# A hybrid decoder block: raw x projected without the row factor in the first chunks, and the last expert group done by column quarters

## The chip, the cores and the metric

The kernel runs on one core of one Trainium2 chip. The metric is the device time of one execution in microseconds (us), lower being better: 1638.94 us before, the median of 3 runs (1638.53 to 1638.99).

## What is computed

The block works on x of 256 tokens by 2048 channels, in float32. Cut to what the change touches:

```python
xn = rmsnorm(h, mix_norm_g)            # x * rsqrt(mean(x*x) + EPS) * g
proj = xn @ w_in                       # 2048 x 9728
... sliding-window attention (first 1536 columns: q, k, v), gated recurrence, branch gates
h = h + merged @ w_out
hn = rmsnorm(h, moe_norm_g)
for each of 32 experts e, on the tokens routed to it (top 2 of one group):
    hb = silu(xb @ w1[e]) * (xb @ w3[e])
    y = hb @ w2[e]                     # 512 x 2048
h = h + the weighted rows of y, added back to their tokens
return rmsnorm(h, final_norm_g)
```

The factor of rmsnorm is one number per token (a row of x), so it can be applied to x or to a product of x.

## The kernel before

Tokens lie in two blocks of 128 rows (TB = 2), channels in 16 blocks of 128 (KD). A float32 product is made of three matmuls: each operand is split into a high part (rounded to fp32r by ScalarE) and a low part (the rest, by VectorE), and `project` (L892) issues high by high, high by low and low by high (L897 to L899). The weights come in units of 4 channel blocks by 512 columns (1 MB): SyncE loads one into `w_raw`, ScalarE makes `w_hi` (`split_hi`, L627), VectorE makes `w_lo` (`split_lo`, L1283), TensorE runs 24 matmuls of 512 columns on it. Four units are in flight (UNITS); a load waits until the unit four earlier is used. Each engine's program is written out by hand and runs in its own order; semaphores tie the engines together.

The head. Units 0 to 11 (N_PRO) are the attention columns, three chunks of 512 columns with four units each. Ahead of them SyncE loads x in two row blocks (L468), the gain `mix_norm_g` spread over 128 partitions (L469), the identity (L470) and the first units (L476). ScalarE takes the mean square of row block 0 (L638), VectorE that of row block 1 (L1275) and then the factor by Newton steps (`rstd`, L1257). VectorE multiplies x by factor and gain into `gates` in four products (L1281), TensorE transposes these (L873), ScalarE and VectorE make act_hi (L645) and act_lo (L1292) from the transposes, and unit 0 starts when the first quarter of both is there (L908). ScalarE copies each finished chunk out of PSUM (L656). Between these the lower bounds of the recurrence are worked out (L1295 to L1313) and transposed by TensorE behind unit 2 (L912). Eight recurrence heads of eight units each, the branch and output projections, the router and then the expert stage follow.

The expert stage runs in 8 groups of 4 experts, in a hardware loop (L1128). Each expert needs six loads of 2 MB (two of w1, two of w3, two of w2), through a ring of eight slots; SyncE issues a load when the slot is used (L537). In a group TensorE gathers the routed rows (L1136), and for each expert multiplies by w1 and w3 (L1164), transposes the hidden rows (L1173) and multiplies by w2 (L1184): 32-row strips of the array work on four column blocks of 512 side by side. ScalarE and VectorE copy the four strips into `yg` (L830, L1596). Behind the fourth expert 8 matmuls of 512 columns return the rows to their tokens (L1196), and VectorE adds them to `resid` (L1602).

The tail. Behind the last group all engines read how many experts overflowed (L1625 for VectorE) and branch over the code for them; this run has none. ScalarE squares row block 0 (L856), VectorE row block 1 (L1649), VectorE makes the factor and scales the rows in four pieces of 1024 columns (L1655), each stored by a transfer of 512 KB (L561).

## Time and profile before

| what | us |
|---|---|
| median of 3 runs | 1638.94 |
| the profiled execution | 1638.18 |
| its span, first to last instruction | 1636.3 |
| TensorE busy (matmuls) | 1243.7 (76%) |
| VectorE busy | 574.3 (35%) |
| ScalarE busy | 372.9 (23%) |

Engines are PE (TensorE matmul), PEld (its weight loads), DVE (VectorE), ACT (ScalarE), POOL (GpSimd) and SP (SyncE); SPq and ACTq are the instructions that issue transfers. Units are us unless marked ns. A matmul's duration in the rows includes its way through the array, so in a stream the spacing is shorter than the duration. A float32 matmul that is not fp32r shows as two records. PEclk is the granted TensorE clock as a share of 2.4 GHz: 1.0 or 0.5, anything between being a stretch with both; in the first microseconds, ahead of the first change that the profile records, it reads 1.00. Releasers are inferred from semaphore events.

### The profile page before, as it was taken

Reading aid. Unit: us, or ns where it says so; the run is one execution under the profiler, and the core shown is the slowest. Engines: PE = TensorE matmul, PEld = TensorE weight load, DVE = VectorE, ACT = ScalarE, POOL = GpSimd, SP = SyncE. Lnnn points to the kernel's source line nnn. Section 1 sums busy time; section 2 is a strip of 40 time slices with the busy share of each in tenths; the row PEclk is TensorE's granted clock in tenths of the full one; section 3 lists DMA queues with packets and bytes.
Section 4 is the critical chain, followed back from the end, with each engine's and each line's share of the span. In section 5 each row is a group of like instructions: output and inputs, shape, how many; then the busy total and the mean of one; then the engine's idle time right before and its main releaser. Section 6 shows DMA issues by size and latency. Waiting matters only on the chain.

```text
span 1636.3 us, 22600 instructions
## 1 busy us (share of the span) xinstructions
PE 1243.7 (76%) x9374; PEld 845.6 (52%) x9374; DVE 574.3 (35%) x970; ACT 372.9 (23%) x516; POOL 15.3 (1%) x49
## 2 busy tenths in 40 slices
PE   4999999999999999875755755755756756647644
PEld 4888888888888888742422422422422423314321
DVE  6447767677676655400200200201102002002004
ACT  4343444434444335310100100100100100000100
POOL 0000000000001000000000000000000000000000
PEclk9999999999999999997978977978987878889877
DMA  6565555555556577899999999999999999999994
GB/s 229 196 189 155 169 166 169 167 157 178 155 180 180 188 269 271 334 395 424 427 427 424 429 425 428 427 424 428 425 426 427 425 427 427 425 427 425 427 427 192
DMA packets 150208, 527.25 MB, mean 322 GB/s; under 512 B 11137, under 2 KB 76945, under 8 KB 116497
## 3 DMA queue, kind: packets, MB, share of 16 engines
q1 hardware_dynamic: 145136, 524.09, 81.5%
q10 hardware_dynamic: 5024, 2.49, 0.5%
q8 instruction: 34, 0.56, 0.1%
q14 instruction: 14, 0.11, 0.0%
HBM read 524.46 MB, written 2.10 MB: 322 GB/s over the span
## 4 chain that ended last, share of the span: by engine, by line
PE 52%; DMA 44%; DVE 2%; issue 1%; SPq 0%; ACT 0%; DVEq 0%; ACTq 0%
DMA wslot<-in_w 44%; PE pair L897 12%; PE pair L899 12%; PE pair L898 12%; PE pair L1164 7%; PE pair L1184 2%; PE four L1136 1%; PE four L1196 1%; PE four L979 1%; DMA norm_g<-in_mix_norm_g 1%; SPq L508 0%; PE four L949 0%; PE four L983 0%; PE four L967 0%; PE four L873 0%
## 5 line engine op out<-in xcount | busy, mean ns | idle before, releaser
L1164 PE MATMUL pair<-wslot,gates 128*32 128x256 f32 x4096 | 322.4, 484 | 260.6 <-DMA wslot<-in_w 260.6
L1164 PEld LDWEIGHTS pair<-wslot,gates 128*32 128x32 f32 x4096 | 175.4, 138 | 412.3 <-issue 373.0
L1286 DVE TENSOR_TENSOR w_lo<-wslot,w_hi 128x2048 fp32r<-128x2048 f32 x108 | 246.4, 2288 | 69.0 <-ACT w_hi L630 68.2
L897 PE MATMUL pair<-w_hi,act_hi 128*128 128x512 f32 x672 | 267.4, 398 | 0.0
L899 PE MATMUL pair<-w_hi,act_lo 128*128 128x512 f32 x672 | 262.6, 391 | 0.0
L898 PE MATMUL pair<-w_lo,act_hi 128*128 128x512 f32 x672 | 262.2, 390 | 0.0
L630 ACT ACTIVATE w_hi<-wslot 128x2048 fp32r<-128x2048 f32 x108 | 206.5, 1913 | 171.5 <-DMA wslot<-in_w_in 85.4
L1592 DVE SCALAR_TENSOR_TENSOR qa<-qa,pair 128x128 f32<-128x128 f32 x32 | 9.2, 288 | 612.2 <-ACT qa L825 612.2
L1184 PE MATMUL pair<-wslot,qa 128*32 128x512 f32 x1024 | 123.3, 611 | 34.0 <-ACT qa L827 19.3
L897 PEld LDWEIGHTS pair<-w_hi,act_hi 128*128 128x128 f32 x672 | 126.7, 189 | 27.2 <-issue 2.7
L899 PEld LDWEIGHTS pair<-w_hi,act_lo 128*128 128x128 f32 x672 | 126.6, 188 | 27.3
L898 PEld LDWEIGHTS pair<-w_lo,act_hi 128*128 128x128 f32 x672 | 126.8, 189 | 25.0
L825 ACT ACTIVATE qa<-pair 128x128 f32<-128x128 f32 x32 | 8.9, 277 | 519.9 <-PE pair L1164 519.9
L1596 DVE COPY gates<-pair 32x512 f32<-32x512 f32 x64 | 44.2, 691 | 172.6 <-PE pair L1184 171.7
L1184 PEld LDWEIGHTS pair<-wslot,qa 128*32 128x32 f32 x1024 | 32.3, 111 | 102.0 <-issue 66.4
L897 PE MATMUL pair<-w_hi,o_hi 128*128 128x512 f32 x192 | 75.5, 393 | 0.0
L898 PE MATMUL pair<-w_lo,o_hi 128*128 128x512 f32 x192 | 74.7, 389 | 0.0
L1136 PE MATMUL four<-qa,gates 128*128 128x128 f32 x512 | 62.8, 282 | 12.1 <-DVE qa L1563 12.1
L830 ACT ACTIVATE gates<-pair 32x512 f32<-32x512 f32 x64 | 37.5, 586 | 150.0 <-PE pair L1184 149.3
L1136 PEld LDWEIGHTS four<-qa,gates 128*128 128x128 f32 x512 | 59.8, 196 | 21.3 <-DVE resid L1602 17.4
L1196 PE MATMUL four<-gates,qa 128*128 128x512 f32 x128 | 56.8, 597 | 13.0 <-DVE gates L1596 13.0
L816 ACT ACTIVATE gates<-four 128x512 f32<-128x512 f32 x32 | 19.1, 597 | 142.9 <-PE four L1136 142.9
(213 smaller groups left out, 828.1 us busy)
## 6 DMA issues: line engine op xcount, KB each, us to landing
wslot<-in_w SPq DMA_DIRECT2D x192, 2048.0 KB, 32.2
wslot<-in_w_in SPq DMA_DIRECT2D x44, 1024.0 KB, 5.0
wslot<-in_w_in SPq DMA_DIRECT2D x128, 256.0 KB, 3.6
wslot<-in_w_out SPq DMA_DIRECT2D x16, 1024.0 KB, 5.0
wslot<-in_w_br_attn SPq DMA_DIRECT2D x8, 1024.0 KB, 5.0
wslot<-in_w_br_hgrn SPq DMA_DIRECT2D x8, 1024.0 KB, 5.0
resid<-in_x SPq DMA_DIRECT2D x4, 1024.0 KB, 7.6
result<-resid SPq DMA_DIRECT2D x4, 512.0 KB, 2.8
```

The lines of the kernel that those rows point to most:

```text
L630: nc.scalar.activation(w_hi[u % UNITS][:, :, :], w_raw[:, u % UNITS], ACT.Copy).then_inc(hi_ready, 1)
L816: nc.scalar.activation(xg[:, 4 * j:4 * j + 4, :], four[:, j, :].rearrange("p (k n) -> p k n", n=P), ACT.Copy).then_inc(xg_copied, 1)
L830: nc.scalar.activation(yg[q * SL:(q + 1) * SL, c * CH:(c + 1) * CH], yp[c * SL:(c + 1) * SL, :], ACT.Copy).then_inc(yg_act, 1)
L897: nc.tensor.matmul(dst[:, b, :], xh, wh, start=(k == first), stop=False)
L898: nc.tensor.matmul(dst[:, b, :], xh, wl, start=False, stop=False)
L899: last = nc.tensor.matmul(dst[:, b, :], xl, wh, start=False, stop=(k == end - 1))
L1136: last = nc.tensor.matmul(flat4[:, k * P:(k + 1) * P], hn_k[:, b, k * P:(k + 1) * P], ghs[:, b, :], start=(b == 0), stop=(b == TB - 1))
L1164: last = nc.tensor.matmul(hp[c * SL:(c + 1) * SL, 0:2 * P], xg[:, kk, q * SL:(q + 1) * SL], wslot[:, at:other + 1:other - at, k * CH + c * ...
L1184: last = nc.tensor.matmul(yp[c * SL:(c + 1) * SL, :], ghT[:, k * SL:(k + 1) * SL], slot_w2(at)[:, k % 2, c * CH:(c + 1) * CH], start=(k == ...
L1196: nc.tensor.matmul(four[:, c, :], swT[:, b * P:(b + 1) * P], yg[:, c * CH:(c + 1) * CH], start=True, stop=True).then_inc(back_ready, 1)
L1286: nc.vector.tensor_tensor(w_lo[u % UNITS][:, :, :], w_raw[:, u % UNITS], w_hi[u % UNITS][:, :, :].bitcast(F32), ALU.subtract)\
L1596: nc.vector.tensor_copy(yg[q * SL:(q + 1) * SL, c * CH:(c + 1) * CH], yp[c * SL:(c + 1) * SL, :])\
```

## The change

In the head, the projections of the three attention chunks (units 0 to 11) take x times the gain, without the row factor, as raw_hi and raw_lo, which lie where `gates` will be later. x is loaded in four blocks of 512 columns, between the weight units; unit 0 comes in two halves, the big part of the constants behind unit 3. The gain is loaded as 16 rows of 128 and transposed by TensorE, so that ScalarE and VectorE apply it as a per-partition factor while they split the transposes of x. The transposes of the next x block stand in the middle of units 0 to 2. Both mean squares go to ScalarE behind unit 3's split, the factor to VectorE, and ScalarE applies it when it copies a finished chunk out of PSUM. For the recurrence heads act_hi and act_lo are built beside units 6 to 13: raw_hi plus raw_lo, times the factor spread by a matmul with ones, split again.

In the tail, the last group is taken out of the loop and written out. Its last expert's w2 comes as four loads of 512 columns, each used by 16 matmuls (32 records) of 128 columns. Behind each quarter the copies, the two return matmuls, the additions and ScalarE's squares of those columns follow, into eight partial sums; the overflow count is read ahead of the group. The factor comes from a sum over the partial sums, and the scaling is done in six pieces.

Context lines and eight columns of indentation are left out, as are declarations and counts that only follow from the rest:

```diff
--- before
+++ after
...
@@ -432,6 +461,12 @@
+def last_w2(c):
+    return wslot[:, slot_of(GX * LOADS - 2 + c // 2), :].rearrange("p (a k n) -> p a k n", a=2, k=4)[:, c % 2]
+def last_bank(c):
+    return pair[1 - c // 2][:, (c // 2 + c + 1) % 2, 0:P]
...
@@ -460,22 +495,31 @@
+out_parts = [(0, slice(0, CH)), (0, slice(CH, 2 * CH)), (0, slice(2 * CH, D)),
+             (1, slice(0, 2 * CH)), (1, slice(2 * CH, 3 * CH)), (1, slice(3 * CH, D))]
...
-    for b in range(TB):
-        sp.dma_start(resid[:, b, :], x[0, b * P:(b + 1) * P, :]).then_inc(x_in[b], 16)
-    sp.dma_start(norm_g[:, :], mix_norm_g[0:1, :].to_broadcast([P, D])).then_inc(g_in, 16)
+    x_cols = x[0].rearrange("(b p) n -> p b n", p=P)
+    half = KU // 2
...
+        if n < 4:
+            sp.dma_start(resid[:, :, n * CH:(n + 1) * CH], x_cols[:, :, n * CH:(n + 1) * CH]).then_inc(xg_in[n], 16)
+        if n == 0:
+            for h, there in enumerate((first_in, unit_in[0])):
+                sp.dma_start(w_raw[:, 0, h * half:(h + 1) * half], w_in_k[:, h * half:(h + 1) * half, 0:CH])\
+                    .then_inc(there, 16)
+            continue
...
-        if n == 1:
+        if n == UNITS - 1:
...
@@ -540,11 +584,16 @@
-    for j in range(GX * LOADS - SLOTS):
+    for j in range(GX * LOADS - SLOTS - 2):
...
+    for c in range(NC):
+        j = GX * LOADS - SLOTS - 2 + c // 2
+        sp.wait_ge(quarter_used, (NE - GX) * 4 + (4 * (j // LOADS) + (1, 1, 2, 2, 3, 4)[j % LOADS]))
+        sp.dma_start(last_w2(c), w2_k[NE - 1][:, :, c * CH:(c + 1) * CH])\
+            .then_inc(last_in[c // 2] if c % 2 else loaded[slot_of(GX * LOADS - 2 + c // 2)], 16)
...
-    sp.wait_ge(quarter_used, 4 * NE)
+    sp.wait_ge(y_chunk, NC)
...
@@ -629,38 +677,59 @@
+    act.dma_start(g_rows, mix_norm_g[0].rearrange("(k p) -> k p", p=P)).then_inc(g_in, 16)
...
-    act.wait_ge(x_in[0], 16)
-    mean_square(0, actT[:, 0:KS, :].rearrange("p a b -> p (a b)"), resid[:, 0, :], D, 0).then_inc(ms_done, 1)
-    split_hi(0, 16)
-    for g in range(4):
-        if g == 2:
-            split_hi(1, 16)
-        act.wait_ge(tp_ready, g + 1)
-        nc.scalar.activation(act_hi[:, 4 * g:4 * g + 4, :],
-                             levp[:, 4 * (g % 2):4 * (g % 2) + 4, :], ACT.Copy).then_inc(tp_copied, 1)
+    act.wait_ge(gT_ready, 1)
+    nc.scalar.activation(gT, pair[0][:, 0, 0:KD], ACT.Copy).then_inc(gT_copied, 1)
+    def raw_split_hi(g):
+        act.wait_ge(xT_ready, g + 1)
+        act.wait_ge(gT_copied, 1)
+        for k in range(4 * g, 4 * g + 4):
+            nc.scalar.activation(raw_hi[:, k, :], levp[:, k % 8, :], ACT.Copy, scale=gT[:, k:k + 1]).then_inc(raw_hi_ready, 1)
+    half = KU // 2
+    raw_split_hi(0)
+    act.wait_ge(first_in, 16)
+    nc.scalar.activation(w_hi[0][:, 0:half], w_raw[:, 0, 0:half], ACT.Copy).then_inc(first_hi, 1)
+    act.wait_ge(unit_in[0], 16)
+    nc.scalar.activation(w_hi[0][:, half:KU], w_raw[:, 0, half:KU], ACT.Copy).then_inc(hi_ready, 1)
+    for n in range(1, UNITS):
+        raw_split_hi(n)
+        split_hi(n, 16)
+    for b in range(TB):
+        mean_square(b, actT[:, b * KS:(b + 1) * KS, :].rearrange("p a b -> p (a b)"), resid[:, b, :], D, 0).then_inc(ms_done, 1)
+    def x_split_hi(g):
+        act.wait_ge(scaled_ready, g + 1)
+        nc.scalar.activation(act_hi[:, 4 * g:4 * g + 4, :], scaled[g % 2], ACT.Copy).then_inc(xh_ready, 1)
...
-    for n in range(2, N_PRO + 3):
-        if n % CU == 2 and n > 2:
+    for n in range(UNITS, N_PRO + 3):
+        if n % CU == 2:
...
-            dst = qa[:, :, c * CH:(c + 1) * CH] if c < 2 else kv[:, :, :]
-            nc.scalar.activation(dst, pair[(c + 1) % 2][:, :, :], ACT.Copy, scale=DH ** -0.5 if c < 2 else 1.0)\
-                .then_inc(pair1_act if c != 1 else pair0_act, 1)
-        if n == CU + 2:
+            act.wait_ge(xs_ready, 2)
+            for b in range(TB):
+                dst = qa[:, b, c * CH:(c + 1) * CH] if c < 2 else kv[:, b, :]
+                at = (2 if c < 2 else 0) + b
+                ins = nc.scalar.activation(dst, pair[(c + 1) % 2][:, b, :], ACT.Copy, scale=stat[:, at:at + 1])
+            ins.then_inc(pair1_act if c != 1 else pair0_act, 1)
+        if n == 2 * CU:
...
+            if n > CU + 2 and n % 2 == 1:
+                x_split_hi((n - CU - 3) // 2)
...
@@ -825,15 +894,39 @@
+            if closing and q == GX - 1:
+                break
...
+    with act.Fori(0, GROUPS - 1) as g:
+        group(g)
...
-    act.wait_ge(scattered, GROUPS * 2 * NC + ONE)
...
+    group(GROUPS - 1, True)
+    def final_square(b, c):
+        return nc.scalar.activation(last_scratch, resid[:, b, c * CH:(c + 1) * CH], ACT.Square, scale=D ** -0.5,
+                                    accum_out=fsq[:, b, c:c + 1])
+    def final_squares(c):
+        for b in range(TB):
+            act.wait_ge(scattered, (GROUPS - 1) * 2 * NC + (c * TB + b + 1) + ONE)
+            final_square(b, c).then_inc(sq_done, 1)
+            act.wait_ge(sq_done, c * TB + b + 1)
+    for c in range(NC):
+        act.wait_ge(y_chunk, c + 1)
+        for j in (0, 1):
+            nc.scalar.activation(yg[(GX - 1) * SL:GX * SL, c * CH + j * P:c * CH + (j + 1) * P],
+                                 last_bank(c)[j * SL:(j + 1) * SL, :], ACT.Copy).then_inc(yg_act, 1)
+        if c:
+            final_squares(c - 1)
+    final_squares(NC - 1)
...
+        act.wait_ge(scattered, GROUPS * 2 * NC + ONE)
...
@@ -902,18 +1000,33 @@
+        if n == CU:
+            pe.wait_ge(gT_copied, 1)
...
-            pe.wait_ge(xl_ready, n + 1)
-        pe.wait_ge(lo_ready, n + 1)
+            pe.wait_ge(raw_ready, n + 1)
+        if n == 0:
+            pe.wait_ge(first_lo, 1)
+        else:
+            pe.wait_ge(lo_ready, n + 1)
...
-            project(pair[(c + 1) % 2], n, k)
-        if n == CU - 2:
+            if n == 0 and k == KU // 2:
+                pe.wait_ge(lo_ready, 1)
+            project(pair[(c + 1) % 2], n, k, raw_parts)
+            if n < UNITS - 1 and k % KU == 1:
+                transpose_x(n + 1)
+        if n == CU:
+            pe.wait_ge(factor_set, 2)
+            pe.wait_ge(c_in, 16 * 3)
+            pe.wait_ge(raw_ready, 4)
+            for b in range(TB):
+                last = nc.tensor.matmul(factors[:, b * P:(b + 1) * P], cst[:, K_ONE:K_ONE + P], row_factor[:, b, :],
+                                        start=True, stop=True)
+            last.then_inc(factors_ready, 1)
+        if n == CU + 1:
...
-            pe.wait_ge(c_in, 16 * 3)
-            pe.wait_ge(xl_ready, 3)
...
@@ -1013,6 +1126,8 @@
+            if i == 0 and u < CU:
+                pe.wait_ge(xl_ready, u + 1)
...
@@ -1187,19 +1305,43 @@
-        pe.wait_ge(yg_act, g * (2 * GX) + 2 * GX + ONE)
-        pe.wait_ge(yg_dve, g * (2 * GX) + 2 * GX + ONE)
+        if not closing:
+            pe.wait_ge(yg_act, g * (2 * GX) + 2 * GX + ONE)
+            pe.wait_ge(yg_dve, g * (2 * GX) + 2 * GX + ONE)
+            for b in range(TB):
+                for c in range(NC):
+                    if b == 1:
+                        pe.wait_ge(scattered, g * (2 * NC) + (c + 1) + ONE)
+                    nc.tensor.matmul(four[:, c, :], swT[:, b * P:(b + 1) * P], yg[:, c * CH:(c + 1) * CH],
+                                     start=True, stop=True).then_inc(back_ready, 1)
+    with pe.Fori(0, GROUPS - 1) as g:
+        group(g)
+    pe.wait_ge(over_ready, 1)
+    n_over = pe.value_load(over_i[0:1, LIST:LIST + 1], min_val=0, max_val=LIST)
+    group(GROUPS - 1, True)
+    copied = GROUPS * 2 * GX - 2
+    for c in range(NC):
+        if c % 2 == 0:
+            wait_load(GROUPS - 1, GX * LOADS - 2 + c // 2)
+        else:
+            pe.wait_ge(last_in[c // 2], 16)
+        for k in range(4):
+            for j in range(4):
+                last = nc.tensor.matmul(last_bank(c)[j * SL:(j + 1) * SL, :], ghT[:, k * SL:(k + 1) * SL],
+                                        last_w2(c)[:, k, j * P:(j + 1) * P], start=(k == 0), stop=(k == 3))
+        last.then_inc(y_chunk, 1)
+        pe.wait_ge(yg_act, copied + 2 * (c + 1) + ONE)
+        pe.wait_ge(yg_dve, copied + 2 * (c + 1) + ONE)
...
-            for c in range(NC):
-                if b == 1:
-                    pe.wait_ge(scattered, g * (2 * NC) + (c + 1) + ONE)
-                nc.tensor.matmul(four[:, c, :], swT[:, b * P:(b + 1) * P], yg[:, c * CH:(c + 1) * CH],
-                                 start=True, stop=True).then_inc(back_ready, 1)
-    pe.wait_ge(over_ready, 1)
-    pe.wait_ge(scattered, GROUPS * 2 * NC + ONE)
-    n_over = pe.value_load(over_i[0:1, LIST:LIST + 1], min_val=0, max_val=LIST)
+            n = c * TB + b
+            if n >= 4:
+                pe.wait_ge(scattered, (GROUPS - 1) * 2 * NC + (n - 3) + ONE)
+            nc.tensor.matmul(four[:, n % 4, :], swT[:, b * P:(b + 1) * P], yg[:, c * CH:(c + 1) * CH],
+                             start=True, stop=True).then_inc(back_ready, 1)
...
+        pe.wait_ge(scattered, GROUPS * 2 * NC + ONE)
...
@@ -1287,22 +1421,37 @@
-    def xl(g):
-        dve.wait_ge(tp_copied, g + 1)
-        nc.vector.tensor_tensor(act_lo[:, 4 * g:4 * g + 4, :], levp[:, 4 * (g % 2):4 * (g % 2) + 4, :],
-                                act_hi[:, 4 * g:4 * g + 4, :].bitcast(F32), ALU.subtract).then_inc(xl_ready, 1)
+    def raw_split_lo(g):
+        dve.wait_ge(gT_copied, 1)
+        for k in range(4 * g, 4 * g + 4):
+            dve.wait_ge(raw_hi_ready, k - k % 2 + 2)
+            ins = nc.vector.scalar_tensor_tensor(raw_lo[:, k, :], levp[:, k % 8, :], gT[:, k:k + 1], raw_hi[:, k, :].bitcast(F32),
+                                                 ALU.mult, ALU.subtract)
+        ins.then_inc(raw_ready, 1)
+    half = KU // 2
+    raw_split_lo(0)
+    dve.wait_ge(first_hi, 1)
+    nc.vector.tensor_tensor(w_lo[0][:, 0:half], w_raw[:, 0, 0:half], w_hi[0][:, 0:half].bitcast(F32), ALU.subtract)\
+        .then_inc(first_lo, 1)
+    dve.wait_ge(hi_ready, 1)
+    nc.vector.tensor_tensor(w_lo[0][:, half:KU], w_raw[:, 0, half:KU], w_hi[0][:, half:KU].bitcast(F32), ALU.subtract)\
+        .then_inc(lo_ready, 1)
+    for n in range(1, UNITS):
+        raw_split_lo(n)
+        split_lo(n + 1, n)
...
-    xl(0)
-    split_lo(1, 0)
-    for g in range(1, 4):
-        xl(g)
-    split_lo(2, 1)
+    dve.wait_ge(ms_done, TB)
+    rstd(stat[:, 0:2], xs_ready)
+    nc.vector.tensor_scalar(stat[:, 2:4], stat[:, 0:2], DH ** -0.5, None, ALU.mult).then_inc(xs_ready, 1)
+    for b in range(TB):
+        nc.vector.tensor_scalar(row_factor[:, b, :], ident, stat[:, b:b + 1], None, ALU.mult).then_inc(factor_set, 1)
+    split_lo(UNITS + 1, UNITS)
...
@@ -1311,8 +1460,22 @@
-    for n in range(2, N_PRO + 2):
+    for n in range(UNITS + 1, N_PRO + 2):
...
+        g = (n - CU - 2) // 2
+        if n < CU + 2:
+            continue
+        if n % 2 == 0:
+            dve.wait_ge(raw_ready, 4)
+            link(nc.vector.tensor_tensor(scaled[g % 2], raw_hi[:, 4 * g:4 * g + 4, :].bitcast(F32),
+                                         raw_lo[:, 4 * g:4 * g + 4, :].bitcast(F32), ALU.add))
+            dve.wait_ge(factors_ready, 1)
+            nc.vector.tensor_tensor(scaled[g % 2], scaled[g % 2], bc(factors.unsqueeze(1), [P, 4, T]), ALU.mult)\
+                .then_inc(scaled_ready, 1)
+        else:
+            dve.wait_ge(xh_ready, g + 1)
+            nc.vector.tensor_tensor(act_lo[:, 4 * g:4 * g + 4, :], scaled[g % 2], act_hi[:, 4 * g:4 * g + 4, :].bitcast(F32),
+                                    ALU.subtract).then_inc(xl_ready, 1)
...
@@ -1618,11 +1784,22 @@
-    group(GROUPS - 1)
-    dve.wait_ge(scattered, GROUPS * 2 * NC + ONE)
+    nc.vector.memset(fsq[:, :, NC:NC + 1], EPS).then_inc(eps_set, 1)
...
+    group(GROUPS - 1, True)
+    for c in range(NC):
+        dve.wait_ge(y_chunk, c + 1)
+        for j in (2, 3):
+            nc.vector.tensor_copy(yg[(GX - 1) * SL:GX * SL, c * CH + j * P:c * CH + (j + 1) * P],
+                                  last_bank(c)[j * SL:(j + 1) * SL, :]).then_inc(yg_dve, 1)
+        for b in range(TB):
+            n = c * TB + b
+            dve.wait_ge(back_ready, (GROUPS - 1) * 2 * NC + (n + 1))
+            h_c = resid[:, b, c * CH:(c + 1) * CH]
+            nc.vector.tensor_tensor(h_c, h_c, four[:, n % 4, :], ALU.add).then_inc(scattered, 1)
+    dve.wait_ge(scattered, GROUPS * 2 * NC + ONE)
...
@@ -1643,17 +1820,17 @@
-    nc.vector.tensor_copy(small[:, 20:21], small[:, 0:1]).then_inc(resid_done, 1)
-    dve.wait_ge(resid_done, 1)
-    link(mean_square_dve(1, gates[:, 1, 0:D], resid[:, 1, :], 12))
-    dve.wait_ge(ms_done, 2)
+        nc.vector.tensor_copy(small[:, 20:21], small[:, 0:1]).then_inc(over_added, 1)
+        dve.wait_ge(over_sq, NC * TB)
...
-    rstd(stat[:, 12:14])
-    for b in range(TB):
-        for cols in (slice(0, D // 2), slice(D // 2, D)):
-            nc.vector.scalar_tensor_tensor(resid[:, b, cols], resid[:, b, cols], stat[:, 12 + b:13 + b], norm_g[:, cols],
-                                           ALU.mult, ALU.mult).then_inc(o_ready, 1)
+    dve.wait_ge(eps_set, 1)
+    dve.wait_ge(sq_done, NC * TB)
+    link(nc.vector.tensor_reduce(stat[:, 12:14], fsq, AX.X, ALU.add))
+    rstd(stat[:, 12:14], eps=False)
+    for b, cols in out_parts:
+        nc.vector.scalar_tensor_tensor(resid[:, b, cols], resid[:, b, cols], stat[:, 12 + b:13 + b], norm_g[:, cols],
+                                       ALU.mult, ALU.mult).then_inc(o_ready, 1)
...
```

## Rows read from the trace of the kernel before

**Rows 1.** The page, part 2: GB/s moved, in 40 equal slices of 40.9 us.

```profile
GB/s 229 196 189 155 169 166 169 167 157 178 155 180 180 188 269 271 334 395 424 427 427 424 429 425 428 427 424 428 425 426 427 425 427 427 425 427 425 427 427 192
```

**Rows 2.** The page, part 4: the chain that ended last, by line.

```profile
DMA wslot<-in_w 44%; PE pair L897 12%; PE pair L899 12%; PE pair L898 12%; PE pair L1164 7%; PE pair L1184 2%; PE four L1136 1%; PE four L1196 1%; PE four L979 1%; DMA norm_g<-in_mix_norm_g 1%; SPq L508 0%; PE four L949 0%; PE four L983 0%; PE four L967 0%; PE four L873 0%
```

**Rows 3.** Timeline of the head: start, length, engine, line, operation, [idle before, releaser].

```profile
0.72 0.85 SPq L468 DMA_DIRECT2D resid<-in_x  x2
...
3.64 1.28 ACT L625 ACT_TABLE_LOAD   x1 [3.64 <-issue]
...
5.74 1.91 ACT L625 ACTIVATE wslot<-resid 128x2048 f32<-128x2048 f32 x1 [0.82 <-DMA resid<-in_x]
...
24.85 1.97 PE L873 MATMUL four<-cst,gates 128*128 128x128 f32 x8 [2.18 <-DVE act_lo L1292]
26.46 0.78 PE L897 MATMUL pair<-w_hi,act_hi 128*128 128x512 f32 x1
```

**Rows 4.** Timeline of ScalarE: the copies that wait for units 3 and 7.

```profile
50.76 1.03 ACT L656 ACTIVATE qa<-pair 128x1024 f32<-128x1024 f32 x1 [4.44 <-PE pair L899]
...
72.52 1.03 ACT L656 ACTIVATE qa<-pair 128x1024 f32<-128x1024 f32 x1 [4.03 <-PE pair L899]
```

**Rows 5.** Timeline of the tail.

```profile
1601.06 4.93 PE L1164 MATMUL pair<-wslot,gates 128*32 128x256 f32 x64 [3.39 <-DMA wslot<-in_w]
...
1607.91 1.92 PE L1184 MATMUL pair<-wslot,qa 128*32 128x512 f32 x16 [0.55 <-ACT qa L827]
...
1610.86 1.92 PE L1184 MATMUL pair<-wslot,qa 128*32 128x512 f32 x16 [1.03 <-DMA wslot<-in_w]
...
1614.42 7.11 PE L1196 MATMUL four<-gates,qa 128*128 128x512 f32 x16 [1.63 <-DVE gates L1596]
...
1621.56 0.69 DVE L1602 TENSOR_TENSOR resid<-resid,four 128x512 f32<-128x512 f32 x1 [0.17 <-PE four L1196]
...
1623.61 2.29 DVE L1254 CUSTOM_DVE_ANT_0 gates<-resid 128x2048 f32<-128x2048 f32 x1
...
1628.12 4.87 DVE L1655 SCALAR_TENSOR_TENSOR resid<-resid,stat,norm_g 128x1024 f32<-128x1024 f32 x4
```

**Rows 6.** Stretches of the head: length, busy per engine, PEclk, DMA share, GB/s.

```profile
4.00:6.00 2.00, 0.00 (x0) 0.00 (x0) 0.00 (x0) 1.18 (x2) 0.00 (x0) 1.00 1.04 423
22.00:24.00 2.00, 0.67 (x7) 0.43 (x4) 2.00 (x2) 2.00 (x2) 0.00 (x0) 0.83 1.05 388
28.00:30.00 2.00, 2.00 (x6) 1.54 (x5) 2.00 (x2) 2.00 (x3) 0.00 (x0) 0.50 0.00 0
30.00:32.00 2.00, 2.00 (x10) 1.61 (x9) 1.97 (x3) 1.78 (x1) 0.00 (x0) 0.96 0.00 0
```

**Rows 7.** Groups by line and shape: busy us, mean ns, idle before.

```profile
L1286 DVE TENSOR_TENSOR w_lo<-wslot,w_hi 128x2048 fp32r<-128x2048 f32 x108 | 246.4, 2288 | 69.0 <-ACT w_hi L630 68.2
L630 ACT ACTIVATE w_hi<-wslot 128x2048 fp32r<-128x2048 f32 x108 | 206.5, 1913 | 171.5 <-DMA wslot<-in_w_in 85.4 <-DMA wslot<-in_w_out 44.7 <-DMA wslot<-in_w_br_hgrn 22.3
...
L726 ACT ACTIVATE o_hi<-four 128x256 fp32r<-128x256 f32 x8 | 3.1, 384 | 13.2 <-PE four L960 13.2
```

**Rows 8.** Stretches of 1 us near the end, columns as in rows 6.

```profile
1600.00:1601.00 1.00, 0.00 (x0) 0.00 (x0) 0.00 (x0) 0.00 (x0) 0.00 (x0) 0.64 0.98 410
1603.00:1604.00 1.00, 1.00 (x16) 0.55 (x12) 0.00 (x0) 0.00 (x0) 0.00 (x0) 0.65 1.03 426
```

**Rows 9.** Timeline of TensorE: short matmuls in a row.

```profile
138.68 1.85 PE L979 MATMUL four<-wslot 128*64 128x64 f32 x56
...
1394.45 3.84 PE L1136 MATMUL four<-qa,gates 128*128 128x128 f32 x32
```

**Rows 10.** Groups by line and shape, small copies and squares of ScalarE.

```profile
L825 ACT ACTIVATE qa<-pair 128x128 f32<-128x128 f32 x32 | 8.9, 277 | 519.9 <-PE pair L1164 519.9
...
L771 ACT ACTIVATE four<-resid 128x512 f32<-128x512 f32 x8 | 4.8, 594 | 8.1 <-DVE resid L1485 8.0
...
L771 ACT ACTIVATION_READ_ACCUMULATOR four<-resid 128x1 f32 x8 | 1.5, 187 | 0.0
```

123 lines of the change are left out of this document (76 added, 47 removed).

## The prediction

> **What bounds the kernel now.** I read the page's slices first. Moved data stays at 424 to 429 GB/s from about 740 us to the last slice but one [rows 1], and the chain that ended last is 44% weight loads of the expert stage and 36% the three projection matmuls L897 to L899 [rows 2]. So there are two stages: one in which TensorE is full (to about 690 us), and one in which the weight stream is full. The stream's first loads are issued as the last projection units free their buffers, so every microsecond won or lost before TensorE's full stretch moves all the rest. The two stretches that the change touches lie outside both stages: the head, and the tail behind the last weights.
>
> In the head, the first x block is usable at 5.74 us, but the first projection matmul starts only at 26.46 us [rows 3]. From then on TensorE has hardly a gap: ScalarE's copies that wait for the ends of units 3 and 7 start at 50.76 and 72.52 us, so a unit (24 matmuls of 512 columns) takes 21.76 / 4 = 5.44 us at the full clock, 0.227 us a matmul [rows 4]. The number to beat is therefore the end of unit 3, 50.7 us, and not the start of unit 0.
>
> In the tail the last expert's w1/w3 matmuls end at 1606.0 us, its w2 matmuls begin at 1607.91 us and wait once for the last load (1610.86 us), the return matmuls run from 1614.42 to 1621.53 us, and the output scaling starts at 1628.12 us and ends at 1632.99 us, 3.3 us before the span does [rows 5].
>
> The sum is made on the profiled execution: 1638.18 us, span 1636.3 us. The median of the runs is 1638.94 us, 0.76 us above it; I add the change to the median.
>
> **The head.** Taken from ahead of the first matmul: both mean squares, the factor, and the four products L1281. What the new order needs:
> The first x load was 1 MB, issued at 0.72 us and used at 5.74 us [rows 3]. The new one is half of that, 1.2 us less at the 423 GB/s of [rows 6], and stands behind one small load: about 5.0 us. ScalarE's table load (3.64 + 1.28 us) moves back by one more DMA issue, some 0.4 us by the spacing of the x issues, and stays hidden. Eight transposes take 1.97 us at the lower clock [rows 3], to 7.0 us. Four ScalarE copies of 128x256 take 0.38 us each, overlapping to some 0.28 us by my estimate: 1.2 us. Then come half a unit's high part, 1.0 us, its low part, 1.2 us (halves of 1.91 and 2.29 [rows 7]), and handovers, 0.2 us. The first projection matmul starts at 10.6 us, 15.9 us earlier than before.
>
> This lead isn't kept. The transposes of the next 512 columns of x stand in the middle of each of units 0 to 2, and ScalarE's queue has that x's four copies ahead of the next unit's high part. So from the end of the transposes the next unit needs 1.2 + 1.9 (ScalarE) + 2.3 (VectorE) + 0.1 = 5.5 us [rows 7], while TensorE has half a unit left. At the full clock a unit's period is 2.7 (half a unit) + 1.0 (eight transposes) + 5.5 = 9.2 us, with TensorE idle for some 2.8. At the lower clock (0.427 us a matmul) it is 5.1 + 1.9 + 5.5 = 12.5 us, with hardly a gap.
>
> Which clock is the question. Before, it fell near 23.3 us, between small groups of transposes (one of the gaps is 2.18 us), and rose near 30.2 us, 3.7 us into unbroken projection [rows 3, 6]. Near the end it fell at 1600.4 us, in a gap of 3.39 us, and rose at 1603.7 us, in mid-burst [rows 5, 8]. A period at the full clock has a gap of 2.8 us that invites the fall; one at the lower clock has nearly none and so lets it rise. I take them in turn, mean 10.8 us: units 0 to 3 start at 10.6, 21.4, 32.2 and 43.0 us.
>
> Behind unit 3's high part (done 2.4 us before that unit starts) ScalarE does both mean squares, 4.0 us at the length of a 128x2048 copy; then VectorE takes the factor, 2.2 us as between 1625.9 and 1628.12 [rows 5], three small products, 0.6, and unit 4's low part, 2.3. Unit 4's high part lies beside the factor. Unit 4 starts 4.0 + 2.2 + 0.6 + 2.3 - 2.4 = 6.7 us behind unit 3, 1.3 us more than unit 3 itself takes: 49.7 us. The matmuls that spread the factors add some 0.6 us, and the lower-bound transposes, which stood ahead of unit 3 before and stand behind unit 5 now, some 0.6 as well (both estimates). 49.7 + 1.2 = 50.9 against 50.7 us: **the head gives +0.2 us**. Bounds: all at the full clock 10.6 + 27.6 + 6.7 + 1.2 = 46.1 us, -4.6 us; all at the lower one, where unit 3 takes 10.2 us, 10.6 + 37.5 + 10.2 + 1.2 = 59.5 us, +8.8 us.
>
> From unit 6 on VectorE has 2 x 2.3 for the weights and some 3.7 us for act_lo in two units, against 10.9 us of TensorE: hidden. If that cover failed, TensorE would wait for one split, 2.3 us. Recurrence head 0's wait for act_lo asks for work done two units earlier. Of the small loads that change places (constants behind unit 3, the gain at the front of ScalarE's queue) only the gain is needed early: 8 KB, with the first x load at best, and behind the 1.6 MB of the other queue, 3.8 us at 423 GB/s, at worst. I take the small end, as nothing stands ahead of it on its own queue, and keep up to +3 us in the range.
>
> **The tail.** w1/w3 land as before, so the w2 work still starts at 1607.91 us. It now comes in four quarters, each followed by its own two return matmuls. The quarters' loads have rows of 2 KB; weights of that shape moved at 388 GB/s in the head [rows 6] against some 427 [rows 1], which adds 1 us to 4 MB and is hidden: the last quarter's turn comes 10 us behind 1607.91. A quarter is 32 records of 128 columns on 32-column strips. The near row is the 56 records of 64 columns on 64-column strips, 1.85 us, 0.033 each: 1.1 us. The far one is the 32 full-width records of the gather, 3.84 us [rows 9]. I take the first, since in both the strips work side by side. Copies: two of 128 columns on each of two engines, 0.28 us each, with handovers 0.7 us [rows 10]. Return: a quarter of 7.11 us less the drain [rows 5], 1.7 us. One quarter takes 3.5 us, and on TensorE they stand in a row: 1607.9 + 14.1 = 1622.0 us, 0.5 us later than before. So the quarters themselves win nothing: this stretch was bound by TensorE's order, not by the last load.
>
> The gain comes behind it. After the last addition (0.69 us, to 1622.75 us) a square of 128x512, 0.59 + 0.19 us [rows 10], replaces the 1.36 us of branch and small copy and the 2.29 us square of a whole row block [rows 5]. With a handover, a reduction (0.25) and the factor (2.0, one link shorter) the scaling starts at 1625.9 instead of 1628.12 us. It is the same 4.9 us of work in six pieces, with the output transfers right behind. **The tail gives -2.2 us**, bounds -3.5 (quarters at the streaming rate, branch hidden) and +1.5 us (0.9 us more a quarter).
>
> The Trainium skill, "TensorE: Matmul & The Clock Gate", section "Back-to-back issue gap", gives about 81 ns per matmul for a sustained stream of weight-load and matmul pairs at 128 columns. By that figure a quarter would take an estimated 2.6 us and the tail would come out nearer +4 us; the 0.033 us a record of [rows 9] speaks against it.
>
> TensorE and the others now read the overflow count ahead of the last group, and the group is unrolled. TensorE waits 3.39 us for data even in the last expert [rows 5], which hides that; without this cover it costs about 1 us.
>
> **Rivals.**
> A, the forecast: head +0.2, tail -2.2: 1636.9 us. Its own spread, with head -2 to +3: 1634.5 to 1640. Chance 0.56.
> B, the clock mostly stays up through the head's gaps: head -3 to -4.6, mean -3.8. For it: gaps of 1.03 and 1.63 us in the tail are followed by full-rate work [rows 5]. Against it: the fall at 23.3 us. 1638.94 - 3.8 - 2.2 = 1632.9 us. Chance 0.22.
> C, slower: TensorE stays at 1.2 GHz for most of units 0 to 3: head +6 to +8.8. The kernel ends slower than before from a mean period of 11.5 us a unit. For it: the matmuls from 24.85 to 30.2 us ran at half rate. Against it: low-clock periods have no gaps. 1638.94 + 7.5 - 2.2 = 1644.2 us. Chance 0.10.
> D, slower: a quarter's 32 records go one after another as in the gather, 3.84 instead of 1.1 us, four times +2.7 us: 1647.9 us. Against it: [rows 9], first line. Chance 0.04.
> E, it does what it says: the 15.9 us are kept. 1638.94 - 15.9 - 2.2 = 1620.8 us. It needs splits that keep a 5.44 us period, against the 9.2 us worked out above. Chance 0.03.
> F, code fetch for the unrolled group or a longer handover eats the tail's gain: 1639.1 us. Chance 0.05.
>
> **How the numbers follow.** Predicted 1636.9 us, of A. The range of 1632.0 to 1642.5 us holds A, F and most of B, and leaves out C's greater part, D, E and B's edge, 0.2 together. A measurement of this kernel can tell about 0.2% (3.3 us) from no change. Faster than that: E, most of B, A's edge, 0.31. Slower: C and D, 0.14. Between: 0.55.
>
> **What would show it.** Right: the first projection matmul near 10.6 us, gaps of 2 to 3 us ahead of units 1 to 3, a granted clock that changes between 0.5 and 1.0 up to some 45 us, unit 3's end within 2 us of 50.7; in the tail, quarters 3.5 us apart and scaling 18 us behind the first. Wrong: no gap ahead of unit 1, a quarter's records over 2 us, a load that lands after its quarter's turn.

## The result and the profile after

The changed kernel takes 1644.55 us (median of 7 runs, 1641.67 to 1646.77) against 1639.18 us (1638.53 to 1639.57, 7 runs) for the one before on the same chips: a ratio of 1.0031, with a 95% interval of 1.0021 to 1.0040. It is slower by 5.4 us, where 1636.9 us and a range to 1642.5 were forecast. Its runs spread over 5.1 us, those of before over 1.0. The profiled execution is the fastest of the seven (1641.67 us, span 1639.9), so its rows explain 3.5 of the 5.4 us; a second profile of the same head, in the first experiment, shows what a slower execution of it does.

**The head.** Timeline of TensorE in the changed kernel: first matmuls of units 0 to 3, and the transposes of x between them (start, length, engine, line, operation, [idle before, releaser]):

```profile
5.67 1.97 PE L968 MATMUL four<-cst,resid 128*128 128x128 f32 x8 [2.02 <-DMA resid<-in_x]
11.60 0.76 PE L995 MATMUL pair<-w_hi,raw_hi 128*128 128x512 f32 x1 [3.96 <-DVE w_lo L1435]
...
22.73 0.47 PE L995 MATMUL pair<-w_hi,raw_hi 128*128 128x512 f32 x1 [3.14 <-DVE w_lo L1420]
...
25.56 1.04 PE L968 MATMUL four<-cst,resid 128*128 128x128 f32 x8
...
32.48 0.77 PE L995 MATMUL pair<-w_hi,raw_hi 128*128 128x512 f32 x1 [3.12 <-DVE w_lo L1420]
...
44.99 0.53 PE L995 MATMUL pair<-w_hi,raw_hi 128*128 128x512 f32 x1 [3.11 <-DVE w_lo L1420]
```

The first projection starts 14.9 us earlier than in [rows 3], and then a unit takes 11.1, 9.75 and 12.5 us instead of 5.44, each time behind a wait of 3.1 us for w_lo. (Unit 0's first matmuls stand 0.43 us apart, the spacing of 1.2 GHz, though the clock column reads 1.00 there, ahead of its first recorded change; that is the 1.4 us more of the first period.) ScalarE and VectorE between the transposes at 25.56 and the matmul at 32.48 show what that wait is made of:

```profile
26.63 1.57 ACT L694 ACTIVATE raw_hi<-four,norm_g 128x256 fp32r<-128x256 f32 x4 [6.37 <-PE four L968]
...
27.58 1.66 DVE L1428 SCALAR_TENSOR_TENSOR raw_lo<-four,norm_g,raw_hi 128x256 fp32r<-128x256 f32 x4 [4.99 <-ACT raw_hi L694]
...
28.07 1.93 ACT L678 ACTIVATE w_hi<-wslot 128x2048 fp32r<-128x2048 f32 x1
...
30.04 2.29 DVE L1420 TENSOR_TENSOR w_lo<-wslot,w_hi 128x2048 fp32r<-128x2048 f32 x1 [0.80 <-ACT w_hi L678]
```

ScalarE stood idle for 6.37 us ahead of raw_hi: it had the next unit's weights in its queue, but behind the split of an x block whose transposes did not exist yet. TensorE's clock in these stretches (length, busy per engine, PEclk, DMA share, GB/s):

```profile
12.00:30.00 18.00, 14.21 (x64) 11.12 (x63) 6.56 (x10) 6.74 (x10) 0.00 (x0) 1.00 0.83 309
...
32.00:38.00 6.00, 5.53 (x14) 4.29 (x15) 0.33 (x1) 0.00 (x0) 0.00 (x0) 0.50 0.31 117
...
40.00:44.00 4.00, 1.89 (x9) 1.21 (x7) 3.10 (x5) 4.00 (x4) 0.00 (x0) 1.00 0.20 39
44.00:46.00 2.00, 1.01 (x3) 0.88 (x4) 1.52 (x4) 2.00 (x3) 0.00 (x0) 0.81 1.00 381
46.00:48.00 2.00, 2.00 (x6) 1.51 (x6) 1.39 (x9) 2.00 (x4) 0.00 (x0) 0.50 0.17 66
```

The clock stays at 2.4 GHz over the first gap, and falls to 1.2 GHz at the gaps ahead of units 2 and 3. ScalarE's copies that wait for units 3 and 7 come 1.57 and 2.48 us later than in [rows 4]:

```profile
52.33 1.27 ACT L723 ACTIVATE qa<-pair,stat 128x512 f32<-128x512 f32 x2 [2.14 <-PE pair L997]
...
75.00 1.27 ACT L723 ACTIVATE qa<-pair,stat 128x512 f32<-128x512 f32 x2 [3.16 <-PE pair L997]
```

The 2.48 us then stay unchanged through the whole projection stage.

**The last group and the tail.** TensorE in the changed kernel:

```profile
1565.23 6.49 PE L1280 MATMUL pair<-wslot,gates 128*32 128x256 f32 x64 [7.96 <-DMA wslot<-in_w]
...
1576.26 6.10 PE L1280 MATMUL pair<-wslot,gates 128*32 128x256 f32 x64 [4.54 <-DMA wslot<-in_w]
...
1596.00 6.46 PE L1280 MATMUL pair<-wslot,gates 128*32 128x256 f32 x64 [7.97 <-DMA wslot<-in_w]
...
1605.80 5.00 PE L1280 MATMUL pair<-wslot,gates 128*32 128x256 f32 x64 [3.33 <-DMA wslot<-in_w]
...
1612.53 1.08 PE L1331 MATMUL pair<-wslot,qa 128*32 128x128 f32 x32 [0.37 <-ACT qa L896]
...
1614.44 1.96 PE L1340 MATMUL four<-gates,qa 128*128 128x512 f32 x4 [0.83 <-DVE gates L1794]
...
1616.33 1.08 PE L1331 MATMUL pair<-wslot,qa 128*32 128x128 f32 x32
```

and VectorE at the end:

```profile
1627.74 0.69 DVE L1800 TENSOR_TENSOR resid<-resid,four 128x512 f32<-128x512 f32 x1 [0.17 <-PE four L1340]
...
1631.55 5.13 DVE L1832 SCALAR_TENSOR_TENSOR resid<-resid,stat,norm_g 128x512 f32<-128x512 f32 x6
```

These are the bursts of the last two experts, each waiting for loads. The first two are 11.03 us apart; in the kernel before they are at 1561.76 and 1571.55 us, 9.79 apart, as are the last two of either kernel. From the first to the last it is 40.57 us here and 39.30 there (1561.76 to 1601.06). So the load stream lands some 1.25 us late at one point and never catches up: I call this the step. The last w1/w3 matmuls start 4.74 us later than in [rows 5]: 2.48 of the head, 1.25 of the step, and 1.0 in between, which comes with the first gather of the expert stage: 6.58 us with the clock at 0.56 over its length, against 5.24 us with 0.72. Behind that, the tail does gain: the scaling starts 19.0 us after the first quarter, against 20.2 us in [rows 5].

In the page two more lines differ: 41 packets of instruction fetch instead of 34, and the four loads of w2 columns take 27.1 us each to land, with an issue that holds SyncE's queue:

```profile
q8 instruction: 41, 0.67, 0.2%
...
wslot<-in_w SPq DMA_DIRECT2D x4, 1024.0 KB, 27.1
```

### The profile page after: what moved, and what is told of

It is laid out like the page before. It is cut to its first block, busy times and chain, and to the rows that moved or that the text cites. A ratio compares the mean times of both kernels' runs of the same rounds, so it can differ in the third digit from the quotient of the medians.

```text
span 1639.9 us, 22873 instructions
## 1 busy us (share of the span) xinstructions
PE 1251.6 (76%) x9475; PEld 852.4 (52%) x9475; DVE 582.6 (36%) x998; ACT 386.8 (24%) x559; POOL 15.3 (1%) x49
## 4 chain that ended last, share of the span: by engine, by line
PE 54%; DMA 41%; DVE 2%; issue 1%; ACT 1%; SPq 0%; DVEq 0%; ACTq 0%
DMA wslot<-in_w 41%; PE pair L995 12%; PE pair L997 12%; PE pair L996 12%; PE pair L1280 7%; PE four L1252 2%; PE pair L1302 2%; PE four L1315 1%; PE four L1092 1%; PE four L1340 0%; DVE w_lo L1420 0%; SPq L552 0%; ACT w_hi L678 0%; PE four L1062 0%; PE four L1096 0%
## 5 line engine op out<-in xcount | busy, mean ns | idle before, releaser
L995 PE MATMUL pair<-w_hi,act_hi 128*128 128x512 f32 x576 | 229.1, 398 | 0.0
L997 PE MATMUL pair<-w_hi,act_lo 128*128 128x512 f32 x576 | 224.7, 390 | 0.0
L996 PE MATMUL pair<-w_lo,act_hi 128*128 128x512 f32 x576 | 224.1, 389 | 0.0
L1302 PE MATMUL pair<-wslot,qa 128*32 128x512 f32 x992 | 119.9, 611 | 30.4 <-ACT qa L896 18.0
L995 PEld LDWEIGHTS pair<-w_hi,act_hi 128*128 128x128 f32 x576 | 108.2, 188 | 23.4 <-issue 2.7
L997 PEld LDWEIGHTS pair<-w_hi,act_lo 128*128 128x128 f32 x576 | 108.1, 188 | 23.3
L996 PEld LDWEIGHTS pair<-w_lo,act_hi 128*128 128x128 f32 x576 | 108.4, 188 | 21.2
L1252 PEld LDWEIGHTS four<-qa,gates 128*128 128x128 f32 x512 | 62.9, 204 | 25.6 <-DVE resid L1768 14.9
L1315 PE MATMUL four<-gates,qa 128*128 128x512 f32 x112 | 49.7, 597 | 11.4 <-DVE gates L1761 11.4
## 6 DMA issues: line engine op xcount, KB each, us to landing
wslot<-in_w SPq DMA_DIRECT2D x4, 1024.0 KB, 27.1
```

Of the source, the lines that this page charges most:

```text
L995: nc.tensor.matmul(dst[:, b, :], xh, wh, start=(k == first), stop=False)
L996: nc.tensor.matmul(dst[:, b, :], xh, wl, start=False, stop=False)
L997: last = nc.tensor.matmul(dst[:, b, :], xl, wh, start=False, stop=(k == end - 1))
L1252: last = nc.tensor.matmul(flat4[:, k * P:(k + 1) * P], hn_k[:, b, k * P:(k + 1) * P], ghs[:, b, :], start=(b == 0), stop=(b == TB - 1))
L1302: last = nc.tensor.matmul(yp[c * SL:(c + 1) * SL, :], ghT[:, k * SL:(k + 1) * SL], slot_w2(at)[:, k % 2, c * CH:(c + 1) * CH], start=(k == ...
L1315: nc.tensor.matmul(four[:, c, :], swT[:, b * P:(b + 1) * P], yg[:, c * CH:(c + 1) * CH], start=True, stop=True).then_inc(back_ready, 1)
```

## The experiments

All are timed beside the kernel before on the same chip in five rounds. "Difference" is between the two medians; before's medians are 1639.06, 1638.89, 1639.28 and 1639.01 us in the four sets.

| kernel | us (lowest to highest) | difference | ratio, 95% |
|---|---|---|---|
| changed kernel | 1644.55 (1641.67 to 1646.77) | +5.4 | 1.0021 to 1.0040 |
| e1_head_only | 1643.98 (1641.84 to 1645.19) | +4.9 | 1.0017 to 1.0035 |
| e2_tail_only | 1640.41 (1639.37 to 1641.69) | +1.35 | 0.9999 to 1.0017 |
| e3_w_first | 1632.72 (1632.36 to 1633.21) | -6.3 | 0.9949 to 0.9976 |
| e4_fill | 1640.05 (1637.99 to 1641.3) | +1.0 | 0.9996 to 1.0014 |
| e5_late_read | 1640.18 (1639.33 to 1641.09) | +1.3 | 0.9998 to 1.0016 |
| e6_unroll | 1640.38 (1639.6 to 1641.17) | +1.5 | 0.9999 to 1.0017 |
| e7_w2_rows | 1645.24 (1644.07 to 1646.1) | +6.35 | 1.0023 to 1.0051 |
| e8_all | 1629.67 (1626.69 to 1630.26) | -9.2 | 0.9926 to 0.9953 |
| e9_w_first_old_tail | 1631.18 (1630.88 to 1632.73) | -8.1 | 0.9939 to 0.9966 |
| e10_squares | 1629.98 (1629.65 to 1631.68) | -9.3 | 0.9934 to 0.9962 |
| e11_unroll_two | 1640.26 (1639.81 to 1641.1) | +1.25 | 0.9999 to 1.0018 |
| e12_unroll_act | 1639.14 (1637.96 to 1639.69) | +0.1 | 0.9991 to 1.0010 |

**Which end costs.** e1_head_only has the change's head and the tail of before, e2_tail_only the other way round.

> The new head with the old tail. The changed kernel's profile puts the end of unit 7 at 75.0 us against 72.5 us before, and its runs spread over 5 us. Theory (head serial, clock alternating between 1.2 and 2.4 GHz in units 0 to 3): 1641.5 to 1646 us, mean near 1643.5, spread over 3 us from run to run, the last weights landing later by what unit 7 is late, and a little for the router's start. Rival (the loss sits in the tail: 4.7 us late at the last w1/w3 matmuls, only 2.5 of it from the head): within 3 us of the time before.

> The old head with the new tail. Theory: the tail wins about 1.3 us behind the last w1/w3 matmuls and loses about 1.2 us ahead of them, as in the changed kernel's profile (1571.55 + 4.7 against + 3.5 at the burst before it): 1638.5 to 1639.5 us, no spread. Rival (my forecast of the tail, -2.2 us): 1637.0 us. Second rival (the tail carries the loss): over 1641 us.

The head alone costs 4.9 us, the tail 1.35, together about the 5.4 us of the whole. The head came out as expected. The tail did not: none of the three times put down for it holds 1640.41 us, and by its interval it is not quite clear of no change. The head's eleven times fall into two bands, four from 1641.84 to 1641.96 us and seven from 1643.94 to 1645.19. Its profile is of the second band. TensorE in e1_head_only:

```profile
12.01 0.77 PE L952 MATMUL pair<-w_hi,raw_hi 128*128 128x512 f32 x1 [3.95 <-DVE w_lo L1366]
...
23.27 0.77 PE L952 MATMUL pair<-w_hi,raw_hi 128*128 128x512 f32 x1 [3.11 <-DVE w_lo L1351]
...
35.65 0.66 PE L952 MATMUL pair<-w_hi,raw_hi 128*128 128x512 f32 x1 [3.10 <-DVE w_lo L1351]
...
46.97 0.77 PE L952 MATMUL pair<-w_hi,raw_hi 128*128 128x512 f32 x1 [3.14 <-DVE w_lo L1351]
```

and its clock, columns as above:

```profile
20.00:24.00 4.00, 0.89 (x3) 0.66 (x3) 2.33 (x2) 0.81 (x1) 0.00 (x0) 0.76 1.04 401
24.00:28.00 4.00, 4.00 (x11) 3.13 (x10) 0.00 (x0) 0.00 (x0) 0.00 (x0) 0.50 0.59 218
...
32.00:36.00 4.00, 0.90 (x4) 0.51 (x3) 2.70 (x3) 1.17 (x1) 0.00 (x0) 0.97 0.58 179
36.00:40.00 4.00, 4.00 (x12) 3.06 (x12) 0.00 (x0) 0.00 (x0) 0.00 (x0) 0.60 0.23 88
...
48.00:52.00 4.00, 4.00 (x11) 3.17 (x10) 3.31 (x15) 4.00 (x5) 0.00 (x0) 0.50 0.06 19
```

Here the clock falls at every one of the three gaps, the mean period is 11.65 us ((46.97 - 12.01) / 3) and unit 7's copy starts at 78.16 us, 5.6 us later than before. The same queues thus give different times by the clock falling at two gaps or at three. That this is what parts the two bands, and what spreads the changed kernel, fits the two profiles but is not shown, as no execution of the faster band of e1_head_only was profiled.

**The clock held up.** e4_fill puts ten matmuls that compute nothing for the result behind each of units 0 to 2, into a free bank, so that TensorE has work in the gap.

```diff
+                if n < UNITS - 1:
+                    for _ in range(10):
+                        nc.tensor.matmul(pair[0][:, 1, 0:P], ident, ident, start=True, stop=True)
```

> The changed kernel, with ten extra 128-column float32 matmuls of the identity into an unused PSUM bank behind each of units 0 to 2 (2.1 us at 2.4 GHz, 4.3 us at 1.2 GHz). They compute nothing and add nothing to the output. Theory (the gaps make the clock fall, and this costs up to 3 us a unit and makes the runs spread): the granted clock stays at 1.0 from unit 0 on, the periods are all near 9.8 us, the median falls by 2 to 5 us to 1640 to 1642 us and the spread is under 2 us. Rival (the clock isn't the cause of the spread): no gain, and as much spread as without.

The granted clock reads 1.00 over the whole stretch, and the periods come out alike, 9.76 and 9.74 us for units 1 and 2:

```profile
8.00:56.00 48.00, 41.21 (x212) 34.65 (x213) 28.07 (x48) 25.84 (x31) 0.00 (x0) 1.00 0.60 214
```

```profile
23.19 0.47 PE L995 MATMUL pair<-w_hi,raw_hi 128*128 128x512 f32 x1 [0.88 <-DVE w_lo L1423]
...
32.95 0.47 PE L995 MATMUL pair<-w_hi,raw_hi 128*128 128x512 f32 x1 [0.91 <-DVE w_lo L1423]
...
42.69 0.47 PE L995 MATMUL pair<-w_hi,raw_hi 128*128 128x512 f32 x1 [0.88 <-DVE w_lo L1423]
```

That takes 4.5 us off the changed kernel and leaves it 1.0 us over the one before, about what the tail alone costs. So the falls of the clock make up about 4.5 us of the head's 4.9, but even with all of it returned the head gains next to nothing: unit 7's copy starts at 72.09 us against 72.52. The spread, 3.3 us, stayed above the 2 us that I had expected: with the clock held in the head, part of the changed kernel's spread remains, and its cause is open.

**The order of two queues.** e3_w_first leaves the work as it is and lets the weights of a unit go ahead of the x block in ScalarE's and VectorE's queues.

```diff
             for n in range(1, UNITS):
-                raw_split_hi(n)
                 split_hi(n, 16)
+                raw_split_hi(n)
...
             for n in range(1, UNITS):
-                raw_split_lo(n)
                 split_lo(n + 1, n)
+                raw_split_lo(n)
```

> The changed kernel, with ScalarE and VectorE splitting unit n's weights ahead of x block n for n = 1 to 3, which is two pairs of lines exchanged. Theory (the lead at the start is lost because the copies of x stand ahead of the weights in both queues, so 5.9 us pass between transposes and matmuls): only 1.4 us of ScalarE and the end of VectorE's four products are left behind the transposes, about 2.7 us, the period falls from 9.8 to 12.5 us to some 6.6 us, unit 3 ends near 38 us and the kernel takes 1626 to 1630 us. Rival (the clock or the loads bound the head, not the order): over 1636 us.

```profile
16.85 1.10 PE L968 MATMUL four<-cst,resid 128*128 128x128 f32 x8
...
30.13 1.04 PE L968 MATMUL four<-cst,resid 128*128 128x128 f32 x8
...
41.66 0.47 PE L995 MATMUL pair<-w_hi,raw_hi 128*128 128x512 f32 x1 [2.02 <-DVE w_lo L1420]
```

The transposes of e3_w_first are 6.64 us apart (16.85, 23.50, 30.13): half a unit of TensorE's own work, the transposes, the other half, and no wait. The clock stays at 1.00 without any fill, the copies of units 3 and 7 start at 40.35 and 64.64 us (-10.4 and -7.9 against [rows 4]), and the whole is 11.8 us faster than the changed kernel. Of the expectation the mechanism held and the size fell short: unit 4 waits 2.02 us for its low part. With unit 3's matmuls ending by 40.3 us, the last raw splits (from 31.21 us), the mean squares (to 36.5) and the factor (to 39.2) all stand ahead of that part, which VectorE starts at 39.23.

**What the tail's step is.** e5_late_read is e2_tail_only with the overflow count read behind the quarters again. e6_unroll is the kernel before, with nothing but the last group of TensorE and of ScalarE written out behind the loop; VectorE's was written out already.

```diff
-            with pe.Fori(0, GROUPS) as g:
+            def group(g):
...
+            with pe.Fori(0, GROUPS - 1) as g:
+                group(g)
+            group(GROUPS - 1)
```

> The new tail with the old head (tail alone: 1640.4 us), with the overflow count read by TensorE, ScalarE and VectorE behind the four quarters again instead of ahead of the last group. In the tail-alone trace TensorE's first gather of the last group starts 12.8 us behind the return matmuls' start against 8.8 us in the kernel before, and a step of 1.5 us more between two load waits follows in the third expert (11.3 instead of 9.8 us). Theory (the late start of the group delays the issue of loads, and this is the step): 1638.5 to 1639 us, the gap between those bursts back to 9.8 us. Rival (the load queue is deep enough; the step has another cause): 1640 to 1640.7 us and the step still there, or the read's own 0.5 us added.

> The kernel before, with the last group of TensorE and ScalarE written out behind a loop of seven, and nothing else changed. Theory (fetching the unrolled code takes transfer time of single DMA engines, 41 instead of 34 fetches in the changed kernel, and the stream's landings wait for the slowest engine): +1 to +1.6 us, near 1640.4 us, with a step of over 1 us between two load waits of the last group. Rival (the step comes from the late read or from the loads by columns): within 0.4 us of the time before.

In e5_late_read the last group's first gather no longer waits for the overflow list (1.62 us of idle time ahead of it, 5.67 in e2_tail_only), and neither the time nor the step goes: 40.85 us from the first burst of the last two experts to the last (1562.08 to 1602.93). In e6_unroll, with the old w2 loads and the old tail, it is 40.84 us (1562.53 to 1603.37), 11.32 of them between the first two:

```profile
1562.53 5.82 PE L1168 MATMUL pair<-wslot,gates 128*32 128x256 f32 x64 [7.96 <-DMA wslot<-in_w]
1573.85 5.28 PE L1168 MATMUL pair<-wslot,gates 128*32 128x256 f32 x64 [5.51 <-DMA wslot<-in_w]
```

By its interval, e6_unroll's +1.5 us is not quite clear of no change, and nor are e2_tail_only and e5_late_read. The profiles are clearer: that stretch takes 40.4 to 40.9 us in all eight that have TensorE's last group written out and its loop left there, and 39.3 us in the five that keep the loop (before, e1_head_only, e9_w_first_old_tail, e10_squares, e12_unroll_act). In e4_fill the extra comes one landing later (1572.76 to 1593.70, 20.94 us for the usual 19.7).

e11_unroll_two writes out the last two groups, e12_unroll_act the last one for ScalarE alone:

> The kernel before with the last two expert groups of TensorE and ScalarE written out behind the loop, nothing else (e6_unroll wrote out one). Theory that straight-line code costs by its own length, each written-out group delaying the load stream by 1.3 to 1.5 us: 2.6 to 3 us over the kernel before, about 1641.8 us, with 46 to 48 instruction fetches in the page and one landing over 10.5 us apart in each of the last two groups. Rival, that leaving the loop costs once, or that the cost in e6_unroll was chance: at most 1.5 us over the kernel before, and one such landing or none.

> The kernel before with the last expert group written out for ScalarE only; TensorE keeps its loop. Theory that the cost of e6_unroll comes with the many more instructions that TensorE has in a group (864 records against some 60 of ScalarE): within 0.5 us of the kernel before, 34 or 35 instruction fetches, no landing over 10.5 us apart. Rival, that any engine leaving its loop costs it: 1.3 to 1.5 us over the kernel before.

The theory that the code costs by its length fell. Timeline of TensorE in e11_unroll_two:

```profile
1443.67 5.67 PE L1169 MATMUL pair<-wslot,gates 128*32 128x256 f32 x64 [7.95 <-DMA wslot<-in_w]
1454.59 5.34 PE L1169 MATMUL pair<-wslot,gates 128*32 128x256 f32 x64 [5.24 <-DMA wslot<-in_w]
...
1563.06 5.71 PE L1169 MATMUL pair<-wslot,gates 128*32 128x256 f32 x64 [7.95 <-DMA wslot<-in_w]
1572.86 5.35 PE L1169 MATMUL pair<-wslot,gates 128*32 128x256 f32 x64 [4.09 <-DMA wslot<-in_w]
```

Its page has 46 fetches, twelve more than before, but one step only (10.92 us), in the first written-out group, whose stretch takes 40.66 us (1443.67 to 1484.33). The last group's takes 39.49, and the whole is at +1.25 us. ScalarE's group alone costs nothing: 34 fetches, 39.33 us. So the cost comes with TensorE leaving its loop, once; e6_unroll and e11_unroll_two wrote out ScalarE's group beside it, and TensorE's alone was not run. The Trainium skill, "Runtime: NRT & Kernel Launch", section "Instruction fetch mechanics", says that code is fetched by DMA in blocks of 16 KiB, and the profile's page agrees (0.67 MB / 41 = 16.3 KB). It calls the cost of crossing a block mostly hidden, and in e11_unroll_two no more than some 1.4 us of it shows, for twelve more fetches.

The traces say where the fetches lie. Between 1500 and 1600 us there is none in the kernel before, in e1_head_only, e9_w_first_old_tail, e10_squares or e12_unroll_act, the five without a step. In seven of the eight with a step one fetch lies between the two bursts that are too far apart; here from 1562 to 1574 us of e6_unroll (packets of instruction fetch, MB, share of the 16 DMA engines' time):

```profile
q8 instruction: 1, 0.02, 0.6%
```

In the eighth, e4_fill, where the step comes one landing later, so does the fetch: none from 1563.0 to 1572.7 us, one from 1572.8 to 1593.7. But e11_unroll_two also has one between 1563.1 and 1572.8 us, in its second written-out group, and no step there. That a fetch delays the landing is therefore supported by its place and not shown, and why the second group's does not delay it stays open: the mean rate from 1556 to 1576 us, around the step, is 424 GB/s in e6_unroll as in before.

**How w2 is loaded.** e7_w2_rows is e2_tail_only with the last w2 as two row loads of 2 MB, as before.

> The new tail with the old head, but the last expert's w2 loaded by rows in two loads of 2 MB as before, still multiplied by column quarters. Theory (loads with rows of 2 KB slow the stream from 426 to 387 GB/s while they stand beside the last w1/w3 loads): the w1/w3 matmuls of the last expert start about 0.7 us earlier, and the quarters start when the last load is there, 1.5 to 3 us later than those matmuls' end allows: 1640 to 1641.5 us. Rival (the loads by columns cause the whole step): under 1639.3 us.

```profile
1612.48 1.94 PE L1255 MATMUL pair<-wslot,qa 128*32 128x128 f32 x32 [3.34 <-DMA wslot<-in_w]
1615.23 3.75 PE L1264 MATMUL four<-gates,qa 128*128 128x512 f32 x4 [0.82 <-DVE gates L1698]
```

The last w1/w3 matmuls start 1.5 us earlier than in e2_tail_only (1602.43 against 1603.98), but the first quarter then waits 3.34 us for all of w2, and behind that wait TensorE runs at 1.2 GHz (PEclk 0.50 from 1612.4 to 1619 us), so that the first two quarters with their returns take 6.44 and 4.65 us instead of 3.80 each. The scaling starts at 1634.99 us instead of 1629.69; 1.8 us of that is the later first quarter, 3.5 the lower clock. The medians are 4.8 us apart, where I had expected 1641.5 us at most: I had priced the wait and not the clock behind it. Within this tail the column loads are needed. Of the step they make up 0.4 us at most: the stretch takes 40.44 us here, 40.87 in e2_tail_only.

**Versions that beat both kernels.** e9_w_first_old_tail is e3_w_first's head with the tail of before. e10_squares adds to it the change's squares alone: ScalarE squares each 128x512 piece behind its addition, with the last group still in the loop. e8_all has e3_w_first's head and the change's quarters, reads the count late, and issues y of quarter c + 1 ahead of the returns of quarter c (VectorE's copies and ScalarE's squares are reordered to match):

```diff
+            last_y(0)
+            for c in range(NC):
+                if c < NC - 1:
+                    last_y(c + 1)
                 pe.wait_ge(yg_act, copied + 2 * (c + 1) + ONE)
```

> Weights ahead of x in the head (as in the run that took 1632.7 us), the late read, and in the tail TensorE multiplies quarter c+1 ahead of the return matmuls of quarter c, with the copies of c+1 ahead of the additions of c on VectorE and of the squares on ScalarE. Theory (a quarter's 3.76 us holds 0.83 us of waiting for copies and the drain of its 32 records, which another quarter's matmuls can fill): quarters 2.8 to 2.9 us apart, scaling starts 3 us earlier: 1629 to 1630 us, 1628 to 1629 if the late read helps too. Rival (VectorE's order, two copies and two additions a quarter, binds instead): over 1632 us.

> The head of e3_w_first (the weights' factors and low parts ahead of the splits of raw x in the queues of ScalarE and VectorE) with the looped last group of before. Theory that the two ends add up independently: e3_w_first took 1632.7 us with the changed tail, and that tail alone cost +1.35 us (e2_tail_only), so this should take about 1631.3 us, with the scaling of y about 20 us after its first matmul, 34 instruction fetches and no step of over 10.5 us between landings of the last group's load stream. Rival, that the tail's cost came only from where its loads met the head's timing: then this takes 1632.5 us or more.

> e9_w_first_old_tail with only one thing taken from the changed tail: the final squares are summed per 128x512 piece by ScalarE behind each addition, with the last group still inside the loop. Theory that the unrolled code, not the earlier squares, is what cost in the changed tail: about 1.5 to 2 us less than e9_w_first_old_tail, near 1629.5 us, with 34 instruction fetches. Rival, that the last additions and the return through the transposes set the end whatever is done with the squares: within 0.5 us of e9_w_first_old_tail.

e9_w_first_old_tail came out at 1631.18 us: the two ends add up. e10_squares scales 17.4 us after its w2 matmuls begin (1601.60), against 19.8 us in e9_w_first_old_tail; its profiled execution is 2.4 us shorter, its median 1.2, with ranges that overlap. e8_all does it in 16.0 us with returns 2.9 us apart, and gives 1.5 us back in the step (40.87 us from 1554.76 to 1595.63). The two end level, some 9 us below the kernel before and 15 below the changed one. The rows of e10_squares:

```profile
1601.60 1.93 PE L1270 MATMUL pair<-wslot,qa 128*32 128x512 f32 x16 [0.55 <-ACT qa L884]
...
1618.98 4.87 DVE L1764 SCALAR_TENSOR_TENSOR resid<-resid,stat,norm_g 128x1024 f32<-128x1024 f32 x4
```

## Why the prediction was wrong

**The head, forecast +0.2 us, measured +4.9 us.** This is the step that failed, and it failed in size. That nearly all of the 15.9 us would be lost again, by splits that stand behind transposes in the middle of a unit, came true. The terms:
- First projection matmul: 10.6 us forecast, 11.60 measured. x was usable 0.7 us later than forecast (5.67 for 5.0), and I had put only ScalarE's work between transposes and matmul; the four low parts of raw x on VectorE (1.66 us) stand on that path too.
- From the end of the transposes to the next unit: 5.5 us forecast, 5.9 measured, so the period at the full clock is 9.75 us and not 9.2. e4_fill shows that value by itself.
- The clock: I took the periods as alternating, mean 10.8 us. The profiled executions have 11.1 (the fastest) and 11.65. The assumption that a period at the lower clock has hardly a gap, and so lets the clock rise for the next one, was wrong: the rise comes in mid-unit, the second half runs at the full clock, and the gap is 3.1 us every time. Mean periods of 11.13 and 11.65 us for 10.8 make 1.0 us over the three in the one profile and 2.6 in the other.
- Behind unit 3 the forecast held where the clock is up: in e4_fill unit 4 starts 6.4 us behind unit 3, forecast 6.7, and unit 7 ends about 1 us later than four plain units would, 1.2 put down for factors and lower-bound transposes. In the other two profiles the clock falls ahead of unit 3 as well, and its matmuls alone take 7.1 and 8.3 us, where the forecast took them to fit into the 6.7.
- The bound at the full clock, -4.6 us, was too good by 4: e4_fill has -0.4 at unit 7. Its first matmul comes 0.8 us late, its first period is 11.77 us, 2.6 more than 9.2, since TensorE starts out at 1.2 GHz, and the next two are 0.55 longer each.

No rival had the mechanism whole. C came nearest: it called the kernel slower from a mean period of 11.5 us, the late first matmul brings that point down to some 11.1 us, and the fastest execution just meets it. But C had TensorE at 1.2 GHz for most of units 0 to 3, and only some 26 and 40 of their 96 matmuls stand at the spacing of 1.2 GHz in the two profiles; the head's 4.9 us lie below C's range of 6 to 8.8. That the kernel's time came out near C's 1644.2 us is luck: the head is 2.6 us below C's 7.5, and the tail 3.6 above the -2.2 that C took over. B (clock up) didn't occur by itself, and would not have given its 3.8 us. E was ruled out for the right reason, the period, yet e3_w_first shows that this period was a matter of the order in two queues. I had written that order down ("ScalarE's queue has that x's four copies ahead of the next unit's high part") and never asked what the other order would do.

**The tail, forecast -2.2 us, measured +1.35 us**, which lies inside the bounds of -3.5 to +1.5 that I gave, by a cause that they were not made for. Behind the first quarter it does gain, 1.2 us instead of 2.2: quarters are 3.8 us apart, not 3.5 (1.08 of records, a wait of 0.83, then 1.89 until the next; I had 1.1, 0.7 and 1.7), while what follows the last addition went as forecast. Their 32 records took 1.08 us, as taken from [rows 9], so D is out; so is the estimate of 2.6 us made from the Trainium skill's "TensorE: Matmul & The Clock Gate", section "Back-to-back issue gap", where the measurement decides. The missed term is ahead of the quarters: the written-out group. Rival F had the group, by way of code fetch, with 2.2 us at the tail's cost, at a chance of 0.05, and I had argued it away by TensorE's wait of 3.39 us. That wait hides what delays TensorE, as e5_late_read shows for the early read of the count. It hides nothing of what delays the load stream that TensorE waits for, and that is where the step is. In e2_tail_only step and gain come to about +0.4 us (1.57 less 1.2); the other 1 us of it has no settled cause. In the profiles it stands where the clock was low: the first gather took 6.74 us in e2_tail_only against 5.24, the last w1/w3 burst 6.56 in e5_late_read against the 4.93 of [rows 5]. Neither is work that the change touches, and before's own runs spread by 2 us.

**The column loads.** I had them 1 us slower and hidden. From 1603 to 1613 us data moves at 378 GB/s, against 425 in the 13 us ahead of it:

```profile
1590.00:1603.00 13.00, 6.46 (x64) 3.27 (x64) 0.00 (x0) 0.00 (x0) 0.00 (x0) 0.61 1.00 425
1603.00:1613.00 10.00, 5.80 (x83) 3.30 (x87) 0.57 (x2) 0.55 (x2) 0.00 (x0) 0.83 1.02 378
```

No quarter waits for a load in any run that has them, so that step held.

## What to carry to other kernels

Starting an engine earlier is worth only what the steady period behind it keeps: work that period out from the queues of the helper engines, and put work whose input is already there (the next weights) ahead of work that waits for the engine you are feeding (the next transposes). Here two swapped pairs of lines were worth 11.8 us. A wait of TensorE for a load covers delays of TensorE, never delays of the loads; before a loop's last turn is written out for a gain of 1 or 2 us, look whether the same gain can be had inside the loop, as e10_squares did, which ended level with the written-out e8_all.

## What the runs showed of the hardware that I had not expected

- A gap of 3.1 us on TensorE brings the fall to 1.2 GHz in some executions and not in others, at the same place: none ahead of unit 1 in one profile, one in the other. The times of the kernels with this gap spread over 5.1 us (the changed kernel) or fell into two bands 2 us apart (e1_head_only); with ten small matmuls in the gap the clock read 1.00 and the spread was 3.3 us.
- TensorE leaving its loop costs 1.1 to 1.6 us of a bandwidth-bound stream, once, seen as one landing too late with an unchanged mean rate, and with one code fetch ahead of it; more straight code behind it cost nothing more, although it brought more fetches.
- The last quarters' loads of 1 MB, with rows of 2 KB, keep SyncE's issue busy for 22.28 us for the four of them; nothing else was due on SyncE then.
